# Sums of squares ahead of the attention projection: the adds move from VectorE to GpSimd

**Profiler page.** One profiled execution on the slowest core, in us unless ns is written; L12 is line 12 of the kernel. 1 busy time (PEld: TensorE's weight loads), 2 busy tenths in 40 slices (PEclk: granted clock), 3 DMA queues, 4 the chain that ended last, 5 costly groups with the idle time before them and its releaser, 6 DMA issues.

```text
span 2932.4 us, 47539 instructions
## 1 busy us (share of the span) xinstructions
PE 2860.6 (98%) x21361; PEld 2721.7 (93%) x21361; DVE 1358.0 (46%) x1756; ACT 782.8 (27%) x1238; POOL 117.4 (4%) x218
## 2 busy tenths in 40 slices
PE   7999999999999999999998999998999999999999
PEld 6999999999999999999996766777999999999999
DVE  5754544444444444745403555556444444444444
ACT  5443522111111111322215444444221111111111
POOL 1010000000000000000001111110000000000000
PEclk9999999999999999999999999999999999999999
DMA  5120211111111111222338667763111111111111
GB/s 190 44 67 18 105 58 44 44 44 44 44 44 44 44 44 44 105 75 90 102 122 275 203 202 248 247 196 123 58 44 44 44 44 44 44 44 44 44 44 61
DMA packets 126249, 253.80 MB, mean 87 GB/s; under 512 B 7585, under 2 KB 88693, under 8 KB 125536
## 3 DMA queue, kind: packets, MB, share of 16 engines
q1 hardware_dynamic: 112960, 189.29, 20.0%
q0 software_dynamic: 11776, 56.96, 5.7%
q10 hardware_dynamic: 1312, 4.52, 0.4%
HBM read 222.72 MB, written 28.02 MB: 86 GB/s over the span
## 4 chain that ended last, share of the span: by engine, by line
PE 91%; DVE 3%; ACT 3%; DMA 2%; SPq 1%; issue 1%; POOL 0%; ACTq 0%; POOLq 0%; DVEq 0%
PE psum L223 63%; PE psum L459 14%; PE psum L1854 3%; PE psum L1911 2%; PE psum L1869 2%; PE psum L1833 2%; PE psum L1882 1%; ACT smp_kt L1965 1%; DMA cache_tile<-in_cache_k 1%; SPq L1804 1%; DMA x_natural<-in_x_prompt 1%; PE psum L1935 0%; DVE att_pt L2036 0%; PE psum L568 0%; ACT att_scores L1982 0%
## 5 line engine op out<-in xcount | busy, mean ns | idle before, releaser
L223 PE MATMUL psum<-h_hi,w_hi 128*128 128x364 f32 (+1 forms) x2592 | 574.9, 330 | 6.5 <-DVE h_lo L289 5.6
L223 PE MATMUL psum<-h_lo,w_hi 128*128 128x364 f32 (+1 forms) x2592 | 571.6, 329 | 0.0
L223 PE MATMUL psum<-h_hi,w_lo 128*128 128x364 f32 (+1 forms) x2592 | 568.7, 328 | 0.0
L223 PEld LDWEIGHTS psum<-h_hi,w_hi 128*128 128x128 f32 x2592 | 448.6, 188 | 10.0 <-issue 6.8
L223 PEld LDWEIGHTS psum<-h_lo,w_hi 128*128 128x128 f32 x2592 | 449.1, 188 | 0.0
L223 PEld LDWEIGHTS psum<-h_hi,w_lo 128*128 128x128 f32 x2592 | 449.0, 188 | 0.0
L205 ACT ACTIVATE w_hi<-w_raw 128x2048 fp32r<-128x2048 f32 x96 | 183.5, 1912 | 665.5 <-PE psum L223 609.1
L459 PE MATMUL psum<-w_hi,h_hi 128*128 128x256 f32 (+1 forms) x1152 | 325.8, 283 | 0.0
L459 PE MATMUL psum<-w_hi,h_lo 128*128 128x256 f32 (+1 forms) x1152 | 323.6, 281 | 0.0
L459 PE MATMUL psum<-w_lo,h_hi 128*128 128x256 f32 (+1 forms) x1152 | 322.9, 280 | 0.0
L1473 DVE TENSOR_TENSOR x_res<-x_res,psum 128x1092 f32<-128x1092 f32 x176 | 227.3, 1292 | 200.3 <-PE psum L223 200.3
(11 more groups left out here) (309 smaller groups left out, 3192.5 us busy)
## 6 DMA issues: line engine op xcount, KB each, us to landing
cache_tile<-in_cache_k SPq DMA_DIRECT2D x64, 512.0 KB, 8.2
cache_tile<-in_cache_v SPq DMA_DIRECT2D x64, 512.0 KB, 5.6
w_raw<-in_w_ffn_gate SPq DMA_DIRECT2D x22, 1024.0 KB, 5.1
w_raw<-in_w_ffn_up SPq DMA_DIRECT2D x22, 1024.0 KB, 5.1
w_raw<-in_w_ffn_down SPq DMA_DIRECT2D x22, 1024.0 KB, 4.9
w_raw<-in_w_in_att SPq DMA_DIRECT2D x12, 1024.0 KB, 7.1
w_raw<-in_w_in_rec SPq DMA_DIRECT2D x10, 1024.0 KB, 5.0
park_x<-x_res POOLq DMA_DIRECT2D x2, 4368.0 KB, 14.0
```

Of the source, the lines that this page charges most:

```text
L223: mm = pe.matmul(PS[:, bank + c, 0:n], st[:, slot, wc:wc + P], mv[:, k, c * CW:c * CW + n], start=(i < NCH), stop=(i >= 3 * NCH * nk - NCH))
```

**Starting point.**

| what | before |
|---|---|
| median of 3 runs | 2932.12 us (2930.24 to 2934.2) |
| profiled execution, time and span | 2934.2 us, 2932.4 us |
| busy share PE / DVE / ACT / POOL | 98% / 46% / 27% / 4% |
| share of PE in the chain that ended last | 91% |
| 1231.0 to 1242.4 us: PE, DVE, POOL busy of 11.40 us | 11.40, 10.69, 0.55 |
| 1539 to 1544 us: PE busy 2.63 of 5.00 us; granted clock there | 1.00 |
| 1544 to 1547 us: granted clock | 0.54 |

**Task.**

```python
def rmsnorm(x, g):
    xf = x.astype(jnp.float32)
    y = xf * lax.rsqrt(jnp.mean(xf * xf, axis=-1, keepdims=True) + EPS)
    return (y * g.astype(jnp.float32)).astype(x.dtype)

def att_qkv(h, w_in, qg, kg):          # h = rmsnorm(x, g)
    q, k, v = jnp.split((h @ w_in).astype(jnp.float32), 3, axis=-1)
    ...
```

**Patch.** The seven adds of the squares (prep_add, k = 1 to 7) go from VectorE, where they stood behind the last h_lo, to GpSimd, where they wait for the sixth h_lo and stand ahead of the store of X to DRAM. The squares get 4 rotating buffers for k = 1 to 7 in place of 6, so ScalarE's squares of k = 5, 6, 7 wait for add 1, 2, 3. The sums on TensorE come after unit 3 in place of unit 5. Squares and adds run over all 1092 columns, not 1088.

```diff
-    SQ8 = [at(f"prep8_sq{n}", O_WORK + o, [P, TE]) for n, o in enumerate(
-        (2 * TA, 0, TA, 3 * TA + 2 * TB, 3 * TA + 2 * TB + 4 * TE, 3 * TA + 6 * TB, 3 * TA + 6 * TB + 4 * TE))]
+    SQ8 = [at(f"prep8_sq{n}", O_WORK + o, [P, TW]) for n, o in enumerate(
+        (2 * TA, 0, TA, 3 * TA + 2 * TB, 3 * TA + 6 * TB))]
 
     def sq_buffer(q, k):
 
         if q == 2:
-            return SQ8[0 if k == 0 else 1 + (k - 1) % 6], max(k - 6, 0)
+            return SQ8[0 if k == 0 else 1 + (k - 1) % 4], max(k - 4, 0)
         return SQ[k if k < NSQ else 1], max(k - NSQ + 1, 0)
...
-        act.activation(to[:, 0:TE], X[:, k, 0:TE], ACT.Square).then_inc(prep_sem["sq_in"], 1)
+        act.activation(to[:, :], X[:, k, :], ACT.Square).then_inc(prep_sem["sq_in"], 1)
...
-        dve.tensor_tensor(total[:, 0:TE], total[:, 0:TE], new[:, 0:TE], ALU.add).then_inc(prep_sem["sq_sum"], 1)
+        dve.tensor_tensor(total[:, :], total[:, :], new[:, :], ALU.add).then_inc(prep_sem["sq_sum"], 1)
...
             if not last:
                 prep_low(dve, q8, G_MIX[1], KT - 1)
-                for k in range(1, KT):
-                    prep_add(dve, q8, k)
             else:
...
-                    if u == NB8 - 2:
+                    if u == NB8P:
                         prep_sums(pe, q8)
...
     def s8_pool(pool):
+        prep_wait(pool, q8, "hl_in", KT - 2)
+        for k in range(1, KT):
+            prep_add(pool, q8, k)
         pool.wait_ge(*ffn0_done(KT - 2))
```

**Effect.** The edit cost 0.54% of the run time.

| | kernel before | changed kernel |
|---|---|---|
| median, same chip | 2930.24 us | 2946.72 us |
| lowest and highest | 2928.68 to 2934.2 us | 2944.14 to 2949.34 us |
| ratio, 95% interval | | 1.0054 [1.0043, 1.0065] |
| profiled execution: time, span | 2934.2, 2932.4 us | 2940.5, 2938.5 us |
| projection, first to last matmul start | 307.90 us | 322.06 us |

The change costs 16.5 us between the medians, 12.6 to 19.0 by the interval. The two profiled executions are only 6.1 us apart in span, so this pair of profiles doesn't show the whole of it: the kernel before was profiled in the slowest of its five executions, the changed kernel in one faster than all five of the table. The sixth and last experiment takes a second profile.

What follows compares the result with a forecast made beforehand. TensorE was taken to bound the kernel, with nothing to gain; a wait of 5 us without turns, 10 with them, plus 1 to 2 for the clock, gave likeliest 10 us, 2942 us, range 2935.5 to 2946.5.

Steps and rivals of the forecast that it cites:

- TensorE had nothing to gain: Query/key/value projection: TensorE runs without a gap, and VectorE's seven adds (9.67 us) are not on its path; nothing to gain.
- GpSimd's price for one add: Adds of the squares on GpSimd: 2.0 to 2.6 us for 128x1092, say 2.3; seven in a chain 16.5 us.
- the way to a time of 2935 us: Strongest way to end not slower: GpSimd adds in 2.0 us, no turns, wait 3 us; chance of same 0.18.
- GpSimd and VectorE take turns: During the adds: two h_lo and one w_lo split exclude GpSimd's adds, which end 5.0 us later.
- The end of the adds: GpSimd's last add before the sums: ends at 1247.3 without turns, at 1252.3 with them.
- the late h_lo lies inside the wait for the sums: Projection, four rotating buffers: the last two h_lo come late, but that wait lies inside the one for the sums.
- The granted clock: TensorE's clock behind a wait: fell to 0.54 in an earlier 3 us window; may add 1 to 2 us.
- The sum: Whole kernel: 5 us without turns, 10 with them, plus the clock; likeliest 10 us, 2942 us; chance of slower 0.80.
- The term of 10 us of waits: TensorE at the sums: a wait of 10 us if GpSimd and VectorE take turns, about 5 us without.

Runs made afterwards that it cites:

- The sixth and last experiment: The changed kernel run once more, unchanged, for a second profile; 1.0049 [1.0035, 1.0063] of the time of the kernel before.

**Why the prediction was right in its mechanism and short in one term.**

The main cause: the last adds of the squares end on GpSimd at 1252.06 us. TensorE, which needs their total before its sums, was ready 8.0 us earlier and had already lost 2.2 us on a late h_lo; then it works at half clock for some microseconds. The query/key/value projection took 322.06 us in place of 307.90, the whole kernel 1.0054 [1.0043, 1.0065] of the time before. With the sums put back two units later and the adds left on GpSimd, the wait at the sums was 2.44 us and the projection 316.25 us.

- That TensorE had nothing to gain: right. It ran without a gap through this stretch before, and moving 9.67 us of adds off VectorE shortened nothing.
- GpSimd's price for one add, estimated as 2.3 us from its smaller operations: it is 2.49 to 2.56 us when no VectorE operation meets it, against 1.29 us on VectorE. The estimate was slightly low, inside the 2.0 to 2.6 given. The lower end was worked out wrong: a straight line through 0.235 us for 64 columns and 0.61 us for 256 gives 2.24 us for 1092, not 2.0, so the way to a time of 2935 us, which needed adds of 2.0 us, had no row behind it. The Trainium skill (GPSIMD Engine Reference, Engine selection) calls GpSimd about 2 times slower than VectorE for operations with two inputs; the trace agrees, 1.93.
- That GpSimd and VectorE take turns where both read two SBUF operands, put at 5.0 us more: right in kind, 3.7 us in size (three adds of 3.41, 3.44 and 4.36 us less 2.5 each). The run with the w_lo split moved behind the adds shows it: the add that had met the split fell from 4.36 to 2.54 us, and the adds ended 1.8 us earlier. Whole operations stand behind each other: the split ended at 1244.46, and the add that had been issued at 1242.45 ended at 1246.81, 2.35 us later. The two h_lo ended at 1236.35 and 1239.89, and the adds issued at 1235.33 and 1238.87 ended 2.39 and 2.42 us later. The Trainium skill (SBUF — State Buffer, who interferes with whom) states that a VectorE operation with two SBUF inputs contends with a GpSimd operation that reads SBUF; these durations agree with it.
- The end of the adds, forecast as 1252.3: 1252.06. That it came so close is luck: the adds began 0.8 us earlier than assumed, their own price was too low, the cost of the turns too high, and the three cancelled.
- That the late h_lo lies inside the wait for the sums (with four square buffers ScalarE's squares wait for adds, and h_hi and h_lo behind them): right. With six buffers back the projection took 322.04 us, and the wait at the sums 10.39 us in place of 8.0 and 2.2.
- The granted clock, priced at 1 to 2 us and then left out of the likeliest time: this is the step that failed. It fell to 0.50 during the wait, the sums took 4.00 us in place of 1.91, and the matmuls behind them ran at 1.2 GHz up to about 1259: 4.0 us, if all that is left of the 14.16 us without the two waits is put down to the clock. With the wait filled by matmuls that nobody reads, the clock stayed at 1.00 and the projection was 3.27 us shorter. In a second profile of the changed kernel the clock fell earlier, behind the wait for h_lo. TensorE then came to the sums later and waited 6.5 us there, and the projection took 323.13 us: 6.5 us of its 15.2 us of loss are outside the two waits.
- The sum: 10 us forecast, 2942 us; the projection lost 14.2 and 15.2 us in two profiles, and the medians are 16.5 us apart, 12.6 to 19.0 by the interval. The measured 2946.72 us lies 0.2 us above the range's upper end of 2946.5. The term of 10 us of waits was met in the first profile (2.2 + 8.0); the clock's 3.3 to 4.0 us there are what was missing. The 1 to 2 us between the projection's loss and the medians have no cause shown and lie within the interval.

What share the earlier place of the sums has was not forecast by itself. With the adds on GpSimd and the sums put back, the projection lost 8.35 us, and the time was 1.0024 [1.0015, 1.0033] of the kernel before; with the adds on VectorE and only the sums moved, it lost 4.05 us and the time was 1.0020 [1.0006, 1.0034]. Each half of the change costs something alone, and both together cost 14.16 us of the projection, 1.8 us more than the two added up.

**What to carry to other kernels.**

Before work is moved to an idle engine, ask when its last result is needed: a slower engine on a chain of dependent steps delays the consumer by the whole chain, however idle it was, and the engine that was relieved may not have been the one that set the end. A consumer that must stand directly behind such a chain wants independent work ahead of it, so don't move the consumer forward in the same change. And price a new wait on TensorE with its clock: here 10.2 us of waiting became 14.2 us of a longer projection, and 8.7 us became 15.2 in a second profile.

**What the runs showed of the hardware.**

The clock fell behind short waits as well, though not always. After a wait of 2.25 us at the sums (only the sums moved), the sums still ran at full speed in 2.17 us, and the next 4 us had 0.57. After one of 2.44 us (only the sums put back), the sums themselves took 3.70 us, and the 4 us from 1254 had 0.52. After the wait of 2.2 us for h_lo the clock stayed at 1.00 in the first profile of the changed kernel and was 0.50 in the run with the split moved.

The changed kernel's attention stage took 583.6 and 591.4 us in two executions, so one pair of profiles (6.1 us apart here, where the medians are 16.5 apart) does not size a change of half a per cent. The clock at the start of that stage does not explain all of such a spread: with six buffers back it was 1.00 for 60 us behind the projection, and the stage took 589.8 us, with 12.0 us of waits for cache tiles where the fastest had 7.3.
